# Holding each of the last 16 weight panels until the second panel ahead of it has landed

**Trace summary.** One profiled execution on the slowest core, in us unless ns is written; L12 is line 12 of the kernel. 1 busy time (PEld: TensorE's weight loads), 2 busy tenths in 40 slices (PEclk: granted clock), 3 DMA queues, 4 the chain that ended last, 5 costly groups with the idle time before them and its releaser, 6 DMA issues.

```text
span 574.8 us, 6166 instructions; the slowest of 8 cores (570.7 to 574.8 us)
## 1 busy us (share of the span) xinstructions
PE 472.0 (82%) x2614; PEld 239.1 (42%) x2614; DVE 109.6 (19%) x214; ACT 104.7 (18%) x227; POOL 63.8 (11%) x78
## 2 busy tenths in 40 slices
PE   3999999999999979999997776767677667666565
PEld 2777774454344444444442231212124435333333
DVE  3699815145300041000000000000000000000001
ACT  6456523353111310211101000000000010000000
POOL 2566910111000030000000000000000000000000
PEclk9999999999999989999999999999999999999999
DMA  8999999999999999999999999999999999999991
GB/s 237 330 324 325 292 349 347 341 341 345 341 320 345 341 343 346 340 330 335 344 343 346 341 331 340 345 341 343 346 335 339 345 337 340 342 344 334 342 315 68
DMA packets 29838, 188.74 MB, mean 328 GB/s; under 512 B 3518, under 2 KB 3567, under 8 KB 8562
## 3 DMA queue, kind: packets, MB, share of 16 engines
q1 hardware_dynamic: 29180, 186.73, 96.0%
q10 hardware_dynamic: 630, 1.61, 1.1%
HBM read 187.78 MB, written 0.54 MB: 328 GB/s over the span
## 4 chain that ended last, share of the span: by engine, by line
DMA 52%; PE 42%; DVE 2%; ACT 1%; SPq 1%; issue 1%; POOL 0%; DVEq 0%
DMA raw<-w_stream 46%; PE bank L396 40%; DMA x_raw<-x_t 6%; DVE ang L821 1%; PE bank L1272 0%; PE bank L1319 0%; PE bank L1189 0%; ACT sp L652 0%; DVE low L829 0%; POOL sp L514 0%; DVE x_lo L821 0%; SPq L437 0%; ACT sq L546 0%; SPq L444 0%; PE bank L1243 0%
## 5 line engine op out<-in xcount | busy, mean ns | idle before, releaser
L396 PE MATMUL bank<-raw,x_g 128*64 128x512 f32 x704 | 163.3, 603 | 42.9 <-DMA raw<-w_stream 38.6
L396 PE MATMUL bank<-raw,hid 128*64 128x256 f32 x704 | 85.4, 385 | 42.1 <-DMA raw<-w_stream 42.1
L396 PEld LDWEIGHTS bank<-raw,x_g 128*64 128x64 f32 x704 | 47.4, 137 | 149.1 <-issue 92.8
L396 PEld LDWEIGHTS bank<-raw,hid 128*64 128x64 f32 x704 | 49.0, 136 | 77.4 <-DMA raw<-w_stream 43.7
L1071 DVE TENSOR_TENSOR gu<-bank,r_ffn 128x512 f32<-128x512 f32 x11 | 7.6, 692 | 211.7 <-PE bank L396 211.7
L396 PE MATMUL bank<-high,x_hi 128*128 128x512 f32 (+1 forms) x80 | 30.9, 386 | 9.6 <-DVE low L829 9.6
L521 POOL TENSOR_TENSOR hid<-gu,act_h 128x256 f32<-128x256 f32 x11 | 8.0, 725 | 223.8 <-ACT act_h L767 223.8
L396 PE MATMUL bank<-low,x_hi 128*128 128x512 f32 (+1 forms) x80 | 30.3, 378 | 0.0
L396 PE MATMUL bank<-high,x_lo 128*128 128x512 f32 (+1 forms) x80 | 29.9, 374 | 0.0
L396 PE MATMUL bank<-raw,mix 128*64 128x512 f32 x128 | 29.4, 599 | 0.5 <-ACT mix L546 0.5
L546 ACT ACTIVATE g_rows<-bank 128x512 f32<-128x512 f32 x11 | 6.6, 597 | 105.0 <-PE bank L396 105.0
(11 more groups left out here) (215 smaller groups left out, 436.7 us busy)
## 6 DMA issues: line engine op xcount, KB each, us to landing
raw<-w_stream SPq DMA_DIRECT2D x166, 1024.0 KB, 32.8
raw<-w_first SPq DMA_DIRECT2D x16, 416.0 KB, 13.6
x_raw<-x_t SPq DMA_DIRECT2D x16, 256.0 KB, 12.1
raw<-w_stream SPq DMA_DIRECT2D x2, 512.0 KB, 28.9
sp<-band_row ACTq DMA_DIRECT2D x2, 496.0 KB, 12.6
matrices<-matrices SPq DMA_DIRECT2D x1, 288.0 KB, 14.1
mask<-mask ACTq DMA_DIRECT2D x1, 256.0 KB, 9.3
y_t<-yg SPq DMA_DIRECT2D x1, 256.0 KB, 2.2
```

The source lines that it names most:

```text
L396: return nc.tensor.matmul(out_, lhs, rhs, start=first, stop=last)
```

**Starting point.**

| what | value |
|---|---|
| time, median of 3 (lowest to highest) | 576.99 us (576.56 to 577.55) |
| the profiled execution: its time, and the span of its slowest core | 576.62 us, 574.8 us |
| spans of the 8 cores | 570.7 to 574.8 us |
| busy: TensorE, VectorE, ScalarE, GpSimd | 82%, 19%, 18%, 11% |
| DMA: moved, mean rate over the span | 188.74 MB, 328 GB/s |
| chain of work that ended last: DMA, TensorE | 52%, 42% |

**Task.**

```python
h = rms_norm(x, g_ffn_pre[layer])
ff = (jax.nn.silu(h @ w_gate[layer]) * (h @ w_up[layer])) @ w_down[layer]   # 2048 -> 5632 -> 2048, f32
x = x + rms_norm(ff, g_ffn_post[layer])
```

**Patch.** SyncE gets one more wait ahead of each of the last 16 issues: it issues panel n when panel n - 2 has landed in full, that is, on all 16 DMA engines. All other waits stay, and so do the transfers and their order.

```diff
 ONCE = (S_ONCE, S_KT, S_QA)
+ABREAST = 2
+N_ABREAST = N_ALL - 16
...
                     sync.wait_ge(E["oa_mm"], KL)
+                if n >= N_ABREAST:
+
+                    sync.wait_ge(w_in[PLACE[n - ABREAST]], 16 * landings(n - ABREAST))
                 if n == N_ALL - 1:
```

**Outcome.** The edit cost 0.95% of the run time.

The kernel became slower: 582.80 us (median of 6 runs, 581.92 to 585.17) against 577.65 us for the kernel before on the same chip (median of 6, 576.56 to 579.35). The ratio is 1.0095, with a 95% interval of 1.0074 to 1.0117, so some 4 to 7 us were lost. The profiled execution of after took 585.17 us, the longest of its six; its slowest core, core 4, has a span of 583.3 us.

What follows compares the result with a forecast made beforehand. The weight stream was taken as the bound: 341 GB/s, a panel every 3.1 us against TensorE's 1.95 us. From 577.0 us, less 1 for the drain plus 0.8 for jitter, gave 576.8 us, range 573.0 to 580.0.

Steps and rivals of the forecast that it cites:

- The drain is a queue that has run uneven, and its bytes are only moved: Stream's end, DMA share falling after 555 us: the catch-up mostly moves to about 510 us, worth 0 to 2 us.
- the four terms: Stretch 550 to 570 us, shortfall against 341 GB/s: 120 + 310 + 1,200 + 1,635 GB/s times us, some 3 MB, up to 8 us.
- One panel in flight covers the round trip: At the held issues: 0.33 us issue plus 2.2 us landing, about 2.5 us, under the 3.1 us one panel covers.
- jitter between the engines: At the held panels: an added cost booked at 0 to 2 us, entered in the sum as 0.8 us.
- The way to the other side: Held issues: under load the trip outlasts its cover by 0.2 us on 16 panels, 3.2 us, about 580 us; slower 0.32.
- TensorE's tail would shorten slightly: After the stream's end: TensorE's tail of 3.7 us gets slightly shorter; the last two panels had become ready almost together.

**Why the prediction was wrong.**

**The drain is a queue that has run uneven, and its bytes are only moved: right.** The prediction said that the leading engines would idle about 50 us earlier, that the laggards would meanwhile go no faster than they did in the old drain, and that this would win little; its sum booked 1 us. The gap indeed went from 555 to 567 us to 510 to 520 us, and the first held panel landed at 519.4 us against 519.2 before. With only the first of the 16 panels held, the kernel took 578.4 us against 577.3, and the stream behind the hold ran at 331 GB/s: evening out the engines gave no time back. During that gap the stream had 93 GB/s at a share of 0.22, 26 GB/s for an engine at work, as in the old drain. (What the gap could have been worth was summed wrongly: the four terms make 3.27 MB, 9.6 us at 341 GB/s and not 8. The forecast didn't use it.)

**One panel in flight covers the round trip: wrong, and this is the step that failed.** The prediction added 0.33 us for an issue and 2.2 us for the output's transfer, which ran when the stream had ended, and held the 2.5 us against the 3.1 us that a panel takes. So its sum put the trip at nothing and added only 0.8 us, for jitter between the engines; the change cost 5.2 us. The main cause of the loss is that the trip isn't covered: with two panels in flight, a panel landed 7.0 us after the landing that had released it, against 6.1 us for two panels of the stream. So each panel took 3.50 us where it had taken 3.06, and the stream fell to 303 GB/s. Three runs show it from three sides. With three panels in flight a hop took 9.1 us, the pace was 3.06 us and the kernel took 576.5 us, not to be told from the 577.3 of before. With one in flight a panel took 5.0 us and the kernel 610.4. With the wait on 32 panels in place of 16 it took 588.4 us, 11.2 more than before. The size of a lone trip was nearly right: 5.0 us less the 2.45 in which the last panels of the kernel before followed each other is an estimate of 2.6. With that trip alone two panels in flight would have been enough, since 5.0 us is under 6.1. What the comparison left out is the load: with a second panel under way the hop grew from 5.0 to 7.0 us. The packets point to the start of each released panel: those over 0.9 us rose from 1.8% to 5.3% of the 8 KB packets and bunched 1.2 to 2.0 us behind the issue, while all others took 0.37 us as before. The release, too, came 0.8 us behind the mean of the 16 engines, in place of 0.35 with one panel in flight. How much each of the two gave, no run shows.

The Trainium skill says in "DMA: Bandwidth & Descriptors", section "Why a DMA increments its semaphore by 16 and not by 1", that the engines finish independently and that only the full 16 means that all data has landed. The trace agrees: the marks of one panel are 8.0 us apart before and 1.4 after. The Trainium skill's "HBM Reference", section "Latency", gives 0.2 us on average and 2 us under high load; no run here shows the memory's part by itself.

**The way to the other side was the right one, its size wasn't.** The prediction named a trip that outlasts its cover by 0.2 us on each of 16 panels, 580 us. It was 0.32 us by the times (5.2 us over 16 panels) and 0.44 by the traces (3.50 us a panel against 3.06).

**TensorE's tail would shorten slightly: wrong, but small.** The prediction took the last two panels to become ready almost together. They landed 2.5 us apart before (564.93 and 567.45 us on core 2), and TensorE ran through because it needs 1.95 us for the first of them and starts on the last one with its first half. From the last landing to the end it is 7.4 us before and after in the median core. On the slowest core it grew to 8.4: TensorE took 5.36 us for the last two panels, where the slowest core of before took 3.67, at a granted clock of 0.68 from 570 to 575 us and after an idle time of 2.08 us in place of 0.51.

**What to carry to other kernels.**

A wait that bounds how much is in flight is free only if the time from one landing to the landing that it releases, under load, is at most the number of transfers in flight times the time that the stream takes for one; here two panels (7.0 against 6.1 us) were too few and three (9.1 against 9.2) enough. Don't take that time from a transfer on an idle queue. An uneven drain at the end of a stream isn't lost time that a wait can win back when the slowest engine has as many bytes to move as before: here, making the others wait for it only moved the gap forward (578.4 us with one hold, 577.3 before).

**What the runs showed that was not expected.**

Once brought together, the engines stay together: with only the first panel held, and the queue deep again behind it, the engines of one panel were still only 1.7 us apart in the mean of the 14 panels that followed (median core), against 8.0 us in the kernel before. So the distance of before had not grown in these last 50 us; it came from further up the stream.

TensorE's clock fell for a few us after some of the longer waits between panels. On core 4 of after this came four times among the held panels, after waits of 1.96 to 2.34 us; on core 2 of the kernel before a wait of 2.27 us passed without it. The timeline of TensorE on core 4 of after, where the kernel before took 1.95 us for a panel, and two stretches of the same core:

```profile
526.28 2.56 PE L398 MATMUL bank<-raw,hid 128*64 128x256 f32 x16 [2.34 <-DMA raw<-w_stream]
...
571.80 5.36 PE L398 MATMUL bank<-raw,hid 128*64 128x256 f32 x32 [2.08 <-DMA raw<-w_stream]
```

```profile
528.00:529.00 1.00, 0.84 (x4) 0.01 (x1) 0.00 (x0) 0.00 (x0) 0.00 (x0) 0.50 0.93 221
529.00:530.00 1.00, 0.54 (x4) 0.35 (x6) 0.00 (x0) 0.00 (x0) 0.00 (x0) 0.50 0.88 303
```

At 0.50 it is at the lower of its two levels (1.2 of 2.4 GHz). The panels concerned took up to 3.22 us, still under the 3.50 from landing to landing, and the chain shown above does not pass through them, so this cost nothing until the last two panels. There the matmuls took 1.7 us longer, and the end of that core came 1.1 us later behind the last landing (8.4 us in place of 7.4). The clock is not what slowed the stream: cores 6 and 7 of after kept the upper level from 217 to 572 us, and their panels still came every 3.40 and 3.34 us, against 3.10 and 3.02 before.
